# Sixteen gathered rows summed on TensorE by diagonal gates, between the batches that build the gate matrices

## The diff under test

The 16 rows of block 12 (`v`, tile 0, head 5) are summed on TensorE: a row is multiplied by a 128 x 128 diagonal matrix of its gates, in two halves of 512 columns, and accumulated in two other banks of PSUM. One half is issued behind every second batch of the mixing stage. ScalarE makes the first eight diagonals ahead of that stage, GpSimd the other eight in it, and GpSimd issues 15 gathers there. The other `v` rows go to one running sum on VectorE. The table of ScalarE's row activations, the place of two score loads, and the order of the end are moved too: the three tiles that are complete first are normalized together, and the fourth by itself.

```diff
@@ -64,7 +64,13 @@
 TOP_AFTER = {**{b: 4 + b for b in range(8)}, **{b: b for b in range(12, 16)}}
 MIX_AFTER = 11
 HOT_DVE, HOT_ACT, HOT_POOL = (0,), (1, 2), (3,)
-GELU_AT = {21: 0, 40: 1, 66: 2, 91: 3, 110: 4}
+GELU_AT = {21: 0, 40: 1, 66: 2, 91: 3, 107: 4, 118: 5}
+PE_HOLE = [(12, k) for k in range(TOPK)]
+PE_TAIL = []
+PE_ROWS = PE_HOLE + PE_TAIL
+DVE_ROWS = [(b, k) for b in range(len(BLOCKS)) for k in range(TOPK) if (b, k) not in PE_ROWS]
+DIAGS = 8
+ENDS = (0, 2, 3, 1)
 
 
 C_IDENT, C_NEGGE, C_NEGONE, C_LE, C_GT, C_ONE = (P * i for i in range(6))
...
+        def row_wait(eng, b, k):
+
+            if (b, k) in PE_ROWS:
+                eng.wait_ge(s("pe_row_used"), PE_ROWS.index((b, k)) + 1)
+            else:
+                eng.wait_ge(row_used, DVE_ROWS.index((b, k)) + 1)
+
         def tile_count(m):
 
...
                                accum_out=gsum[:, h:h + 1])
-                act.wait_ge(row_used, TOPK * (block_of("u", t, h) + 1))
+                row_wait(act, block_of("u", t, h), TOPK - 1)
                 act.activation(hidg[:, TOPK * h:TOPK * h + TOPK], hid[:, TOPK * h:TOPK * h + TOPK], ACT.Gelu).then_inc(s("row_gelu"), 1)
+
+            pe_blocks = sorted({b for b, k in PE_ROWS})
+
+            def row_diags(mine):
+
+                for b, k in mine:
+                    r = PE_ROWS.index((b, k))
+                    act.wait_ge(s("wrow_ready"), pe_blocks.index(b) + 1)
+                    if r >= DIAGS:
+                        act.wait_ge(s("pe_row_used"), r - DIAGS + 1)
+                    n = TOPK * BLOCKS[b][2] + k
+                    act.activation(diag[:, r % DIAGS, :], ident, ACT.Copy, scale=wrow[:, n:n + 1]).then_inc(s("diag_ready"), 1)
+
+            def tile_squares(order):
+
+                for i in order:
+                    act.wait_ge(x_ready, NT * 4 + i + 1)
+                    act.activation(yout[:, ENDS[i], :], xf[:, ENDS[i], :], ACT.Square, accum_out=ssq[:, i:i + 1]).then_inc(usq_ready, 1)
+
+            def tile_root(order):
+
+                act.wait_ge(usq_ready, part_count(4, 0, order[-1]))
+                root(meps[:, order[0]:order[-1] + 1])
 
             for n in range(NKEYS):
                 if n == 96:
...
                     act.activation(gates_d[:], gates_d[:], ACT.Exp).then_inc(s("gates_exp"), 1)
+                if n == NKEYS - 2 and PE_HOLE:
+                    row_diags(PE_HOLE[:DIAGS])
             act.wait_ge(s("slots_tr"), 1)
             act.activation(slot_t[:].rearrange("p a t -> p (a t)"), ps[:, 2:4, :].rearrange("p a b -> p (a b)")[:, 0:3 * ND], ACT.Copy).then_inc(s("slots_ready"), 1)
             act.wait_ge(s("slots_ready"), 1)
...
@@ -1086,23 +1131,47 @@
                     ins = pool.tensor_scalar(hot1[:, b % 2, m, :], cst[:, C_IOTA:C_IOTA + P], slot_t[:, 1, c:c + 1], slot_t[:, 0, c:c + 1], ALU.is_equal, ALU.mult)
                 ins.then_inc(s("hot1_pool"), 1)
 
+            def hole_diag(r):
+
+                b, k = PE_HOLE[r]
+                pool.wait_ge(s("pe_row_used"), r - DIAGS + 1)
+                n = TOPK * BLOCKS[b][2] + k
+                pool.tensor_scalar(diag[:, r % DIAGS, :], ident, wrow[:, n:n + 1], None, ALU.mult).then_inc(s("diag_ready"), 1)
+
+            gathered = [0]
+
+            def gather_next():
+
+                b, k = divmod(gathered[0], TOPK)
+                if k == 0 and BLOCKS[b][0] == "u":
+                    pool.wait_ge(s("head_done"), top_done(*BLOCKS[b][1:]))
+                gathered[0] += 1
+                gather(b, k)
+
+            late = 1 if PE_HOLE else 0
             load_scores(0)
             load_scores(1)
-            for b, (kind, t, h) in enumerate(BLOCKS):
-                if kind == "u":
-                    pool.wait_ge(s("head_done"), top_done(t, h))
+            for b in range(len(BLOCKS)):
                 for k in range(TOPK):
                     if k == RING and b == MIX_AFTER + 1:
                         pool.wait_ge(s("slots_ready"), 1)
                         for m in range(ND // 4):
                             first_hot(m)
+                            if PE_HOLE and m % 4 == 3 and m > 3:
+                                if m // 4 <= TOPK - DIAGS:
+                                    hole_diag(DIAGS + m // 4 - 1)
+                                gather_next()
                         load_scores(8)
                         load_scores(9)
-                    if k == TOPK // 2 and b - 1 in TOP_AFTER and TOP_AFTER[b - 1] - 2 < 12:
-                        q = TOP_AFTER[b - 1] - 4 + 2
-                        if q not in (8, 9) and q < 12:
-                            load_scores(q)
-                    gather(b, k)
+                    if k == RING:
+                        if b - 1 in TOP_AFTER and TOP_AFTER[b - 1] < 10:
+                            q = TOP_AFTER[b - 1] - 4 + 2
+                            if q < 8:
+                                load_scores(q)
+                        if b - 1 - late in (12, 13):
+                            load_scores(TOP_AFTER[b - 1 - late] - 2)
+                    if TOPK * b + k == gathered[0]:
+                        gather_next()
 
 
         def tensor_program(pe):
@@ -1584,6 +1653,16 @@
                         transpose(ps[:, 2, ND + P * i:ND + P * i + P], pick_d[:, i, 0, :])
                         ins = transpose(ps[:, 3, P * i:P * i + P], pick_d[:, i, 1, :])
                     ins.then_inc(s("slots_tr"), 1)
+            def row_half(r, half):
+
+                b, k = PE_ROWS[r]
+                mine = [n for n, (c, _) in enumerate(PE_ROWS) if BLOCKS[c][1] == BLOCKS[b][1]]
+                j, count = row_count(b, k)
+                if half == 0:
+                    pe.wait_ge(row_landed[j], 16 * count)
+                    pe.wait_ge(s("diag_ready"), r + 1)
+                return pe.matmul(ps[:, 6 + half, :], diag[:, r % DIAGS, :], rows[j][:, 512 * half:512 * half + 512], start=r == mine[0], stop=r == mine[-1])
+
             pe.wait_ge(s("hg_ready"), NKEYS)
             for b in range(ND // 4):
                 pe.wait_ge(s("hot_dve"), b + 1)
...
+                if PE_HOLE and b % 4 == 1:
+                    row_half(b // 4, 0)
+                if PE_HOLE and b % 4 == 3:
+                    row_half(b // 4, 1).then_inc(s("pe_row_used"), 1)
             pe.wait_ge(s("mixed"), ND // 4)
             for n in range(NKEYS):
                 j, count = tile_count(NKEYS + n)
...
@@ -2190,12 +2276,18 @@
 
             rows_done = [0]
 
+            def head_weights(t, h):
+
+                c = slice(TOPK * h, TOPK * h + TOPK)
+                v.wait_ge(s("row_gelu"), PEER_HEADS * t + h + 1)
+                link(v.reciprocal(grec[:, h:h + 1], gsum[:, h:h + 1]))
+                return v.scalar_tensor_tensor(wrow[:, c], gates_g[:, t, c], grec[:, h:h + 1], hidg[:, c], ALU.mult, ALU.mult)
+
             def next_row():
 
-                b, k = divmod(rows_done[0], TOPK)
+                b, k = DVE_ROWS[rows_done[0]]
                 rows_done[0] += 1
                 kind, t, h = BLOCKS[b]
-                c = slice(TOPK * h, TOPK * h + TOPK)
                 n = TOPK * h + k
                 j, count = row_count(b, k)
                 if kind == "u":
@@ -2203,13 +2295,11 @@
                     v.tensor_tensor_reduce(rows[j][:], rows[j][:], h2_s[:, t, :], 1.0, 0.0, ALU.mult, ALU.add, hid[:, n:n + 1]).then_inc(row_used, 1)
                     return
                 if k == 0:
-                    v.wait_ge(s("row_gelu"), PEER_HEADS * t + h + 1)
-                    link(v.reciprocal(grec[:, h:h + 1], gsum[:, h:h + 1]))
-                    link(v.scalar_tensor_tensor(wrow[:, c], gates_g[:, t, c], grec[:, h:h + 1], hidg[:, c], ALU.mult, ALU.mult))
+                    link(head_weights(t, h).then_inc(s("wrow_ready"), 1) if (b, 1) in PE_ROWS else head_weights(t, h))
                 v.wait_ge(row_landed[j], 16 * count)
-                v.wait_ge(row_used, TOPK * b + k - 1)
-                acc = row_sums(k % 2)
-                if h == 0 and k < 2:
+                v.wait_ge(row_used, rows_done[0] - 1)
+                acc = row_sums(0)
+                if h == 0 and k == 0:
                     v.tensor_scalar(acc, rows[j][:], wrow[:, n:n + 1], None, ALU.mult).then_inc(row_used, 1)
                 else:
...
-            def sum_rows(t):
-                v.wait_ge(row_used, TOPK * (block_of("v", t, PEER_HEADS - 1) + 1))
-                link(v.tensor_copy(h2_s[:, t, :], row_sums(0)))
-                link(v.tensor_tensor(h2_s[:, t, :], h2_s[:, t, :], row_sums(1), ALU.add))
-
-            def add_rows(t):
-                link(v.tensor_tensor(h2_s[:, t, :], h2_s[:, t, :], gate2f[:], ALU.mult))
-                v.tensor_tensor(xf[:, t, :], xf[:, t, :], h2_s[:, t, :], ALU.add).then_inc(x_ready, 1)
+            def own_sums(t):
+
+                v.wait_ge(row_used, 1 + max(n for n, (b, k) in enumerate(DVE_ROWS) if BLOCKS[b][:2] == ("v", t)))
+                return row_sums(0)
+
+            def add_dense():
+
```

(79 more changed lines are left out.)

## What the kernel has to compute

```python
def peer_ffn(h, wq, subkeys, u, v):
    ...
    best_v, best_pos = lax.top_k(cand, PEER_TOPK)
    expert = jnp.take_along_axis(cand_i, best_pos, axis=-1)
    gates = jax.nn.softmax(best_v, axis=-1).astype(h.dtype)
    ...
    def block(args):
        xb, eb, gb = args
        ub = jnp.take(u, eb, axis=0)
        hid = jax.nn.gelu(jnp.einsum('tkd,td->tk', ub, xb), approximate=False) * gb
        vb = jnp.take(v, eb, axis=0)
        return jnp.einsum('tk,tkd->td', hid, vb)
...
        x = x + gate2 * peer_ffn(h2, peer_wq[l], peer_subkeys[l], peer_u[l], peer_v[l])
    return rms_norm_2(x, final_norm_w)
```

## Baseline

| what | us |
|---|---|
| median of three runs | 3220.48 |
| the profiled execution, own time | 3224.84 |
| its span | 3223.1 |
| TensorE matmul busy | 2783.3 |
| VectorE busy | 1669.3 |
| ScalarE busy | 904.7 |
| GpSimd busy | 1319.7 |
| DMA | 584.37 MB, mean 181 GB/s |

### Profiler output for the unedited kernel

The page is one execution under the profiler, slowest core; times in us unless marked ns, Lnnn a source line. Parts: engine busy times, 40 slices in busy tenths (PEclk is TensorE's granted clock), DMA queues, the critical chain, the costliest instruction groups (busy, mean ns, idle before and its releaser), DMA issues.

```text
span 3223.1 us, 32518 instructions
## 1 busy us (share of the span) xinstructions
PE 2783.3 (86%) x12170; PEld 2124.6 (66%) x12170; DVE 1669.3 (52%) x3196; ACT 904.7 (28%) x1682; POOL 1319.7 (41%) x979
## 2 busy tenths in 40 slices
PE   8999997889888889999896789999969799989800
PEld 6756886768777768887775668888857644434300
DVE  1021044742124234341305637999844999756698
ACT  3255234423323333222325232111101930000000
POOL 4411434634435314434342132444344544544574
PEclk9999998899998999999998799999989999999955
DMA  4300322013223216663331032999978069999997
GB/s 152 98 1 1 98 85 77 10 33 98 72 98 114 76 40 184 190 183 123 85 99 40 1 118 82 380 389 388 366 301 340 12 252 380 403 409 409 409 377 279
DMA packets 216990, 584.37 MB, mean 181 GB/s; under 512 B 23921, under 2 KB 48642, under 8 KB 216322
## 3 DMA queue, kind: packets, MB, share of 16 engines
q1 hardware_dynamic: 137312, 301.22, 27.7%
q0 software_dynamic: 74688, 271.61, 21.6%
q10 hardware_dynamic: 4834, 9.46, 0.9%
HBM read 574.88 MB, written 7.35 MB: 181 GB/s over the span
## 4 chain that ended last, share of the span: by engine, by line
PE 66%; DVE 13%; DMA 9%; issue 5%; POOL 3%; ACT 2%; another core or an unknown queue 1%; SPq 0%; DVEq 0%; ACTq 0%; POOLq 0%
PE ps L1578 14%; PE ps L1144 13%; PE ps L1146 13%; PE ps L1145 13%; DMA rows<-in_v,expert 5%; DMA rows<-in_u,expert 3%; POOL rows L1078 3%; PE ps L1235 2%; DVE rows L2203 2%; PE ps L1110 1%; DVE ps L2215 1%; DVE hg L2244 1%; PE ps L1247 1%; DVE hot L2233 1%
## 5 line engine op out<-in xcount | busy, mean ns | idle before, releaser
L983 POOL TENSOR_TENSOR wlo<-wraw,whi 128x1024 fp32r<-128x1024 f32 x258 | 620.9, 2413 | 991.8 <-ACT whi L533 991.6
L533 ACT ACTIVATE whi<-wraw 128x1024 fp32r<-128x1024 f32 x258 | 271.4, 1059 | 873.4 <-PE ps L1146 758.4
L1578 PE MATMUL ps<-haff,stream 128*128 128x256 f32 x2048 | 451.2, 384 | 35.6 <-issue 23.8
L1578 PEld LDWEIGHTS ps<-haff,stream 128*128 128x128 f32 x2048 | 394.9, 193 | 91.3 <-issue 34.8
L1603 PE MATMUL ps<-stream,hg 128*128 128x512 f32 x1024 | 441.4, 594 | 9.1 <-DMA stream<-in_v 8.3
L1144 PE MATMUL ps<-hhi,whi 128*128 128x512 f32 x1096 | 432.4, 395 | 17.5 <-DVE hlo L1712 5.3
L1146 PE MATMUL ps<-hhi,wlo 128*128 128x512 f32 x1096 | 429.7, 392 | 0.0
L1145 PE MATMUL ps<-hlo,whi 128*128 128x512 f32 x1096 | 429.4, 392 | 0.0
L1078 POOL DMA_INDIRECT rows<-in_v,expert x256 | 247.2, 966 | 304.2 <-DVE ps L2215 161.1
L1603 PEld LDWEIGHTS ps<-stream,hg 128*128 128x128 f32 x1024 | 195.3, 191 | 254.6 <-issue 244.5
L1078 POOL DMA_INDIRECT rows<-in_u,expert x256 | 262.4, 1025 | 232.9 <-DVE hid L2203 103.6
(11 more groups left out here) (439 smaller groups left out, 4134.9 us busy)
## 6 DMA issues: line engine op xcount, KB each, us to landing
stream<-in_ut SPq DMA_DIRECT2D x128, 512.0 KB
stream<-in_v SPq DMA_DIRECT2D x128, 512.0 KB
wraw<-in_w_in SPq DMA_DIRECT2D x96, 512.0 KB
wraw<-in_w_ada SPq DMA_DIRECT2D x48, 512.0 KB
wraw<-in_w_gu SPq DMA_DIRECT2D x88, 256.0 KB
wraw<-in_w_down SPq DMA_DIRECT2D x22, 512.0 KB
wraw<-in_w_br_ssm SPq DMA_DIRECT2D x16, 512.0 KB
wraw<-in_w_xkv SPq DMA_DIRECT2D x16, 512.0 KB
```

Of the source, the lines that this page charges most:

```text
L533: act.activation(whi[:, n % WSLOTS, 0:kn, :], wraw[:, n % WSLOTS, 0:kn, :], ACT.Copy).then_inc(w_hi, 1)
L983: pool.tensor_tensor(wlo[:, n % WSLOTS, 0:kn, :], wraw[:, n % WSLOTS, 0:kn, :], whi[:, n % WSLOTS, 0:kn, :].bitcast(F32), ALU.subtract).th ...
L1578: ins = pe.matmul(ps[:, n % 2, 0:ND], stream[j][:, k, :], haff2[:, 1, k, :], start=k == 0, stop=k == KD - 1)
```

## Measured

The edit saved 1.2% of the run time.

The kernel after takes 3182.1 us (median of six runs, 3178.18 to 3186.64) against 3221.36 us (3219.6 to 3225.12); the ratio is 0.9877 with a 95% interval of 0.9864 to 0.989.

The account below looks back on a forecast made before the run. The prediction took the last row to set the end, each row saved being worth the last regime's price. 21.6 + 1 - 7 - 3 gave about 12.5 us less, 3208 us, with 3194 to 3222 for eight times in ten.

Parts of the forecast that it names:

- the change acts in three stages, the mixing stage, the v stream and the last rows: Mixing loop of TensorE, VectorE and ScalarE, 1.50 us a batch; TensorE-bound v stream; then gathers alone, 1.43 us each.
- One running sum costs 3 us at the end: Last rows: each VectorE sum waits for the one before, about 0.05 us on 60 rows, 3 us more.
- Sixteen rows fewer at the end, 21.6 us less: After the v stream: 16 rows saved at 1.35 us each, between 1.25 and 1.43, so 21.6 us less.
- The mixing stage, 7 us more: Half rows take 0.86 us per two batches against 0.74 idle, 4 us; with delays from GpSimd's queue, 7 us.
- The end, 1 us less: Last tile: copy and addition, 1.22 us each, go, but a second inverse root comes in: 1 us less.
- The sum: Whole kernel: 21.6 + 1 - 7 - 3, about 12.5 us less, 3208 us.
- The strongest way to the other side: Mixing stage: half rows and GpSimd's queue break the loop, 1.95 us a batch, 3230 us; slower was given 0.11.

## Review

### Why the prediction was wrong

The main cause of the measured outcome is the wait that the one running sum brings ahead of the mixing stage. Each sum of a `v` row now waits for the sum just before, which makes it 1.39 us instead of 1.20; the gathers of `v` rows, which wait for the sums, come one in 1.39 us instead of one in 1.25 at the head of a burst; and TensorE, which stood still in the u stream for 33.4 us in bursts of gathers, no longer does (idle time 35.6 and 2.2 us, of which 2.2 lie ahead of the stream in both). With that wait alone put into the kernel before it took 3191.9 us instead of 3221.5; with two faster sums put back there alone, the kernel after took 3215.5 us instead of 3182.1; and with VectorE untouched and GpSimd slowed to the same 1.39 us by a useless operation, the kernel before took 3188.9 us instead of 3221.0.

- **The step that failed: the change acts in three stages, the mixing stage, the v stream and the last rows.** It acts ahead of them too. The sums of the first five blocks of `v` rows run beside the u stream, through the same function with the same new wait. The u stream got 38.8 us shorter, of 40.1 us between the profiled spans; the three stages named and the end got 0.3 us shorter together.
- **One running sum costs 3 us at the end.** It was taken only as a cost, and too small a one: 0.05 us a row was allowed, the sums went from 1.25 to 1.38 us, and with one running sum but no row on TensorE the last rows took 156.0 us instead of 148.8, so 7.2 us. That its slowness could be worth something elsewhere was not considered, though the profile of the kernel before listed 35.6 us of idle time in the u stream.
- **Sixteen rows fewer at the end, 21.6 us less.** The direction was right and the size was not: between the kernels with and without them on TensorE the last rows differ by 16.7 us (156.0 and 139.2), 1.04 us a row where 1.35 were counted. With the slower sums taken off, the end got only 9.6 us shorter.
- **The mixing stage, 7 us more.** It got 11.7 us longer. The forecast had the right parts (TensorE's half rows, GpSimd's queue) and too little of them; how much each of the two took was not measured. ScalarE's diagonals, 2.44 us behind a wait of 4.06, hold up its start and were left out; the u stream, to which they count, is 3.3 us longer with the rows on TensorE than without.
- **The end, 1 us less.** It is 2.1 us less.
- **The sum.** The 16 rows on TensorE were forecast to bring 21.6 us and to cost 7 in the mixing stage. With and without them the profiled spans differ by 1.5 us and the medians by 5 us (3182.1 and 3187.2), with intervals of the ratio that overlap. That the kernel got faster at all, as forecast, is therefore owed for the most part to a wait that was counted as a loss. The strongest way to the other side, 1.95 us a batch, did not come: a batch takes 1.74 us.

That the sums were slowed by the wait and not by the one place in PSUM is shown too: with two places and the new wait they take 1.39 us. The Trainium skill ("VectorE: DVE Perf Modes", section "The DRAIN you can't avoid") says of eight copies in a row on VectorE that a semaphore behind each costs nothing extra. For the sums of this case the trace differs: a wait for the sum just before instead of the one before that makes 16 of them take 22.17 us instead of 20.00 at the end of the rows, and the measurement decides.

### What to carry to other kernels

A change in a shared helper acts wherever the helper runs: list all stages that call it before costing one. Where an engine that should be busy has idle time in a stage, as TensorE had 35.6 us in the u stream, ask of every change what it does to the pace of the transfers there; a slower consumer can make the kernel faster when it slows a burst of transfers beside another engine's work. And a transfer that nobody needs yet can be issued too fast: 0.14 us more for each gather of a `v` row ahead of the mixing stage was worth 32 us here.

### What the runs showed of the hardware

TensorE is held up in a burst of gathers though its data is there. In the kernel before, between 2360 and 2370, queue 0, the gathers', took all of the DMA engines and nothing came from queue 1, the stream's. SyncE, which issues the stream, issued one tile at 2349.54 and the next at 2369.96. The line of the queue, and that of SyncE:

```profile
q0 software_dynamic: 1118, 4.08, 102.6%
```

```profile
2349.54 20.75 SPq L500 DMA_DIRECT2D stream<-in_ut  x2
```

Queue 1 moved nothing from 2356 to 2372, so what SyncE had issued, all four buffers of the stream, had landed by then. In the code SyncE and ScalarE both wait there for a product of TensorE. With four banks of PSUM for its products instead of two, TensorE's matmuls in such a burst came mostly 0.7 to 2.1 us apart instead of 0.22, and the kernel was no faster (3221.1 us against 3227.4, ratio 0.9966 to 1.0011). The stream itself was served slowly at the start of the burst (16.1% for queue 1 from 2344 to 2348). It is therefore not simply a queue that gets too little: the Trainium skill ("DMA: Bandwidth & Descriptors", section "Queues, rings and completion order") has each DMA engine go round between the queues that it has work for, and the trace agrees as far as it goes, with 65.0% and 37.5% in the kernel after, where the stream asks for 512 KB in 3.45 us (152 of 410 GB/s), and nothing asked for where queue 1 is empty.

What holds TensorE's instructions then is not shown by any run here and stays open. Nor is the limit: the stalls came where a burst began with eight gathers of `v` one in 1.25 us and went on with rows of `u` at about that pace, and not where the first eight came one in 1.39 us, though three to six gaps behind them were about 1.25 us again. At the start of the u stream of the kernel before eight gathers came 1.25 to 1.37 us apart (2021 to 2030), and TensorE did not stop. So the pace of eight gathers alone does not decide; that the length of the burst counts too is likely and not shown.
